# Two transformer layers on one core: index products, key search and first output split moved

**Profile.** The page is one execution under the profiler, slowest core; times in us unless marked ns, Lnnn a source line. Parts: engine busy times, 40 slices in busy tenths (PEclk is TensorE's granted clock), DMA queues, the critical chain, the costliest instruction groups (busy, mean ns, idle before and its releaser), DMA issues.

```text
span 1261.1 us, 23016 instructions
## 1 busy us (share of the span) xinstructions
PE 1177.6 (93%) x8942; PEld 1117.5 (89%) x8942; DVE 879.3 (70%) x1540; ACT 660.1 (52%) x1008; POOL 84.9 (7%) x79
## 2 busy tenths in 40 slices
PE   6999889999989999999988999999999889899996
PEld 6998788889989999999976899999998768899996
DVE  5775764366557887777666678877766676788875
ACT  5773123145445655557554556555566446556553
POOL 0064231020001000000000010000000000000000
PEclk9999579899999999999988999999999989999998
DMA  9431100254344555546312245555473123455541
GB/s 364 167 129 66 35 35 17 68 167 138 130 166 156 201 200 197 192 155 207 110 67 68 101 159 205 199 191 200 148 230 105 46 68 134 151 200 200 200 166 50
DMA packets 37680, 182.40 MB, mean 145 GB/s; under 512 B 4320, under 2 KB 4592, under 8 KB 29296
## 3 DMA queue, kind: packets, MB, share of 16 engines
q1 hardware_dynamic: 36896, 178.63, 40.1%
q0 software_dynamic: 720, 2.88, 0.7%
HBM read 180.45 MB, written 1.05 MB: 144 GB/s over the span
## 4 chain that ended last, share of the span: by engine, by line
PE 64%; issue 17%; DVE 13%; ACT 4%; DMA 1%; POOL 1%; SPq 0%; DVEq 0%; POOLq 0%; ACTq 0%
PE ps L644 17%; PE ps L645 16%; PE ps L646 16%; DVE w_lo L1985 4%; ACT w_hi L1466 2%; PE ps L1314 1%; DVE arena L2568 1%; PE ps L1053 1%; DMA raw<-in_ffn_b 1%; PE ps L1340 1%; PE ps L1154 1%; PE ps L1165 1%; POOL stat L1860 1%; DVE arena L2597 1%; PE ps L1327 1%
## 5 line engine op out<-in xcount | busy, mean ns | idle before, releaser
L1985 DVE TENSOR_TENSOR w_lo<-raw,w_hi 128x1024 fp32r<-128x1024 f32 (+4 forms) x243 | 383.4, 1586 | 110.7 <-ACT w_hi L1466 110.4
L644 PE MATMUL ps<-hT_hi,w_hi 128*128 128x256 f32 x1408 | 399.7, 284 | 16.5 <-DVE w_lo L1985 9.6
L645 PE MATMUL ps<-hT_lo,w_hi 128*128 128x256 f32 x1408 | 395.5, 281 | 0.0
L646 PE MATMUL ps<-hT_hi,w_lo 128*128 128x256 f32 x1408 | 395.1, 281 | 0.0
L1466 ACT ACTIVATE w_hi<-raw 128x1024 fp32r<-128x1024 f32 (+4 forms) x243 | 325.3, 1345 | 123.3 <-PE ps L646 113.1
L644 PEld LDWEIGHTS ps<-hT_hi,w_hi 128*128 128x128 f32 x1408 | 270.5, 192 | 21.9 <-issue 9.7
L645 PEld LDWEIGHTS ps<-hT_lo,w_hi 128*128 128x128 f32 x1408 | 269.0, 191 | 0.0
L646 PEld LDWEIGHTS ps<-hT_hi,w_lo 128*128 128x128 f32 x1408 | 268.9, 191 | 0.0
L644 PE MATMUL ps<-w_hi,hT_hi 128*128 128x378 f32 (+2 forms) x448 | 159.9, 357 | 15.4 <-DVE w_lo L1985 11.9
L644 PE MATMUL ps<-a_hi,w_hi 128*128 128x256 f32 x560 | 157.4, 281 | 0.7 <-DVE a_lo L2118 0.7
L646 PE MATMUL ps<-a_hi,w_lo 128*128 128x256 f32 x560 | 156.3, 279 | 0.0
(11 more groups left out here) (344 smaller groups left out, 1340.1 us busy)
## 6 DMA issues: line engine op xcount, KB each, us to landing
raw<-in_ffn_b SPq DMA_DIRECT2D x63, 1024.0 KB, 5.6
raw<-in_ffn_b SPq DMA_DIRECT2D x63, 512.0 KB, 3.7
raw<-in_win SPq DMA_DIRECT2D x32, 756.0 KB, 4.4
raw<-in_win SPq DMA_DIRECT2D x20, 776.0 KB, 6.1
raw<-in_wo SPq DMA_DIRECT2D x24, 512.0 KB, 4.2
raw<-in_wk SPq DMA_DIRECT2D x8, 512.0 KB, 3.8
raw<-in_wv SPq DMA_DIRECT2D x8, 512.0 KB, 4.3
raw<-in_wout SPq DMA_DIRECT2D x8, 512.0 KB, 4.5
```

The lines of the kernel that those rows point to most:

```text
L644: pe.matmul(out, a_hi_, b_hi, start=start, stop=False)
L645: pe.matmul(out, a_hi_, b_lo, start=False, stop=False)
L646: return pe.matmul(out, a_lo_, b_hi, start=False, stop=stop)
L1985: dve.tensor_tensor(w_lo[:, slot, lo:hi], raw[:, slot, lo:hi], w_hi[:, slot, lo:hi].bitcast(F32), ALU.subtract).then_inc(lo_done[part], 1)
```

**Starting point.**

| | before |
|---|---|
| time, median of 3 runs | 1268.61 us (1263.98 to 1275.47) |
| the profiled execution's own time | 1262.91 us |
| its span in the profile | 1261.1 us |
| granted TensorE clock, mean | 0.961 |
| TensorE (PE) busy | 1177.6 us, 93% |
| VectorE (DVE) busy | 879.3 us, 70% |
| ScalarE (ACT) busy | 660.1 us, 52% |
| chain that ended last | PE 64%, issue 17%, DVE 13%, ACT 4% |

**Task.**

```python
for l in range(2):
    z = rms_norm(x, g_attn[l]) @ w_in[l]              # 256 x 3016
    c_q, c_kv, k_pe, z_dil, z_dsa, z_qi, z_ki, z_wi = split(z)
    o_a = mla_attention(c_q, c_kv, k_pe, ...)         # 4 heads; norms the latents, then w_uq and w_ukv
    o_b = dilated_attention(...)                      # 8 heads
    # 4 heads; the indexer picks the keys of each query:
    dots = einsum('bqhd,bsd->bqhs', q_idx, k_idx)     # 8 index heads of width 32
    score = einsum('bqhs,bqh->bqs', relu(dots), w_idx)
    score = where(causal, score, -inf)
    sel = top_k(score, 64)                            # softmax over the 64 kept keys
    x = x + concat(o_a, o_b, o_c) @ w_o[l]
    u = causal_dwconv(rms_norm(x, g_ffn[l]) @ w_up[l], ...)
    x = x + (silu(gate) * up) @ w_down[l]
```

**Change tried.** The two index products `dots(0)` and `dots(1)` go from behind chunk 4 and inside chunk 5 to inside chunk 3 and behind it, and with them their ReLU on ScalarE and the scores on VectorE (`score_of`). The transposes of the latents go from behind chunk 3 to inside chunk 4, and `latent_up` from inside chunk 4 to behind it. The passes of the key search are laid out by hand: four behind the rotations of `between(4)`, three each in steps 0 and 1, one in each of steps 2 to 9; before, one and two in turn over steps 0 to 11. The first chunk of the output weights is split in steps 3 and 5 and no longer ahead of step 2; the later ones follow at steps 7 to 20. `score` and `dsa_mask` get other places in the buffer. `output` can make its eight products in two parts, but every call makes both.

```diff
         p_sb, pT = area(6912, 3, 2, T), area(8448, 2, 2, T)
-        dsa_mask, score = area(6144, TT, T), (area(6656, T), area(9472, T))
+        dsa_mask, score = area(10240, TT, T), (area(9984, T), area(9472, T))
...
-        LAYER_SPLITS = {7: (1, 0), 8: (2, 0), 9: (1, 1), 10: (2, 1), 12: (3, 0), 14: (3, 1), 16: (4, 0), 18: (4, 1)}
+        LAYER_SPLITS = {3: (0, 0), 5: (0, 1), 7: (1, 0), 9: (1, 1), 10: (2, 0), 12: (2, 1), 14: (3, 0), 16: (3, 1), 18: (4, 0), 20: (4, 1)}
         LAYER_EARLY = 7
-        TOPK_AT = [2 * (TOPK // 8 + 1) * i // 12 for i in range(13)]
+        TOPK_OF = {"heads": 4, 0: 3, 1: 3, 2: 1, 3: 1, 4: 1, 5: 1, 6: 1, 7: 1, 8: 1, 9: 1}
+        assert sum(TOPK_OF.values()) == 2 * (TOPK // 8 + 1)
         GROUPS = [(4 * g, t) for t in range(TT) for g in range(2)] + [(8 + 4 * g, t) for t in range(TT) for g in range(2)] + [(16, t) for t in range(TT)]
...
-            def output(c0, k, o_hi=None, o_lo=None):
+            def output(c0, k, parts=(0, 1), o_hi=None, o_lo=None):
...
                 o_hi, o_lo = (hT_hi[:, k], hT_lo[:, k]) if o_hi is None else (o_hi, o_lo)
-                chunk(c0 + i, kk)
-                for j in range(KT):
+                if 0 in parts:
+                    chunk(c0 + i, kk)
+                for j in range(4 * parts[0], 4 * parts[-1] + 4):
                     ins = mm3(ps[:, j // 2, j % 2 * T:j % 2 * T + T], hi[:, kk, j * P:(j + 1) * P], lo[:, kk, j * P:(j + 1) * P],
...
                         ins.then_inc(bank_done, 1)
-                ins.then_inc(used, 1)
+                if 1 in parts:
+                    ins.then_inc(used, 1)
...
                     pe.wait_ge(l_["dve_lat"], 2 * (l + 1))
-                    pe.wait_ge(n_copied, row_no(N_MID))
                     for t in range(TT):
...
-                    pe.wait_ge(l_["act_up"] if t == 0 else l_["act_relu"], 2 * (l + 1) if t == 0 else 2 * l + 1)
+                    if t == 0:
+                        pe.wait_ge(l_["act_ix"], 2 * (l + 1))
+                        pe.wait_ge(n_copied, row_no(N_MID))
+                    else:
+                        pe.wait_ge(l_["act_relu"], 2 * l + 1)
                     for h in range(8):
...
                         pe.wait_ge(at_ol, 4 + 8 * l + j + 1)
-                        output(b + IN2_CHUNKS, j, o_of(hT_hi, a_hi, j), o_of(hT_lo, a_lo, j))
+                        output(b + IN2_CHUNKS, j, (0, 1), o_of(hT_hi, a_hi, j), o_of(hT_lo, a_lo, j))
...
                     if i == 3:
-                        pe.wait_ge(l_["dve_n"], l + 1)
-                        for t in range(TT):
-                            pe.wait_ge(l_["act_ix"], 2 * l + t + 1)
-                            for j in range(3):
-                                ins = pe.transpose(ps[:, 4 + t, j * P:(j + 1) * P], z[:, t, YCQ + j * P:YCQ + (j + 1) * P], ident)
-                            ins.then_inc(l_["pe_lat"], 1)
+                        dots(1)
                     if i == 4:
-                        dots(0)
+                        latent_up()
                     if i == 5:
-                        pe.wait_ge(l_["act_relu"], 2 * l + 2)
                         pe.wait_ge(l_["dve_mq"], l + 1)
...
-                    if (i, quarter_) == (4, 2):
-                        latent_up()
-                    if (i, quarter_) == (5, 2):
-                        dots(1)
+                    if (i, quarter_) == (3, 2):
+                        dots(0)
+                    if (i, quarter_) == (4, 1):
+                        pe.wait_ge(l_["dve_n"], l + 1)
+                        pe.wait_ge(l_["act_relu"], 2 * l + 2)
+                        for t in range(TT):
+                            for j in range(3):
+                                ins = pe.transpose(ps[:, 4 + t, j * P:(j + 1) * P], z[:, t, YCQ + j * P:YCQ + (j + 1) * P], ident)
+                            ins.then_inc(l_["pe_lat"], 1)
                     if (i, quarter_) == (6, 1):
...
-            def columns(c0, n, cols, k, between=None):
+            def columns(c0, n, cols, k, between=None, own=False):
                 def out(i, slot):
...
                     ins.then_inc(z_out, 1)
-                section(act, c0, n, 0 if between else 2, 0 if between else n - 2, split, out, between=between)
+                section(act, c0, n, 0 if between else 2, 0 if between else n - 2,
+                        (lambda c, slot, size: split(c, slot, size) if c < c0 + n else None) if own else split, out, between=between)
...
                                              ACT.Copy), l_["act_ix"])
+                        relu(0)
+                        relu(1)
                     if i == 3:
...
                             s(act.activation(z[:, t, 0:256].rearrange("p (h c) -> p h c", c=64), kv[:, :, 64:128], ACT.Copy), l_["act_up"])
-                    if i == 4:
-                        relu(0)
-                        relu(1)
                     if i == 5:
...
                             step(n)
-                columns(b, IN2_CHUNKS, IN2_COLS, k, between)
+                columns(b, IN2_CHUNKS, IN2_COLS, k, between, own=True)
                 for i in range(LAYER_EARLY, LAYER_STEPS):
...
+                found = [0]
+
+                def best_of(place_):
+
+                    for _ in range(TOPK_OF.get(place_, 0)):
+                        best_keys(found[0])
+                        found[0] += 1
+
                 def step(i):
...
                         split_part(wo + c, c % 2, chunk_size(wo + c), part)
-                    for at in range(TOPK_AT[i], TOPK_AT[i + 1]) if i < 12 else ():
-                        best_keys(at)
+                    best_of(i)
...
                     if i == 2:
+                        if l == 0:
+                            copy_row(N_MID)
                         dve.wait_ge(l_["act_ss"], 4 * (l + 1))
...
                         s(ins, l_["dve_n"])
-                        if l == 0:
-                            copy_row(N_MID)
+                        score_of(0)
                     if i == 3:
...
                             s.fence()
+                        score_of(1)
                     if i == 4:
...
                         latent_heads()
-                        score_of(0)
+                        best_of("heads")
                     if i == 5:
...
                         step(1)
-                        score_of(1)
                     if i == 6:
...
                 mean(N_MID + 2 * l)
-                section(dve, b, IN2_CHUNKS, 1, 1, lambda c, slot, size: split(c, slot, size) if c > b + 2 else None,
+                section(dve, b, IN2_CHUNKS, 1, 1, lambda c, slot, size: split(c, slot, size) if b + 2 < c < wo else None,
                         lambda i, slot: None, between=between)
...
                     step(i)
```

**After the run.** The edit saved 1.0% of the run time.

| | before | after |
|---|---|---|
| time, median | 1266.38 us (1263.98 to 1275.47, 4 runs) | 1252.65 us (1248.61 to 1260.27, 4 runs) |
| ratio | | 0.9896, 95% interval 0.9852 to 0.9939 |
| profiled execution, its span | 1262.91, 1261.1 us | 1260.27, 1258.5 us |
| granted clock, mean | 0.961 | 0.964 |

What follows compares the result with a forecast made beforehand. TensorE was taken to bound the kernel, running dry twice a layer. First gap 11 plus second gap 10 minus late latents 3 made 18 us, rounded down to 17 for scatter: 1252 us, range 1239 to 1266.

Steps and rivals of the forecast that it cites:

- the second gap: TensorE idle during steps 7 to 11: five fewer search passes and one split fewer give 5 us a layer, clock included.
- The first gap: TensorE idle ahead of step 2: moving scores and split off VectorE gives some 6 us in layer one, 5 in two.
- The late latents: Behind chunk 5: `latent_up` ends later, rotations start some 3 us later, TensorE may wait 1 to 2 us in both layers.
- The slower way: Inside chunks 5 and 6: ScalarE's splits fall behind, 8 us a layer lost, second gap stays: 1276 us; chance slower 0.09.

**Why the total was right, and which of its terms were not.**

The forecast was 1252 us, and 1252.65 was measured. That the two are less than 1 us apart is luck: the direction and the second gap were right, two other terms were far off. The two layers explain 9.1 of the 13 us of the ratio; the profiles show no other stage in which the change could act, and the ratio's interval (8 to 19 us) holds the 9.1.

**The main cause is the new place of the output splits.** Put alone into the kernel of before it takes 7.7 us off the two layers, and the kernel goes from 1263.18 to 1255.18 us (ratio 0.9923, 0.9892 to 0.9953); with the splits alone put back the changed kernel took 1264.31 us, 0.9971 of before (0.9932 to 1.0011). It works in two places: no split stands ahead of step 2, where the softmax of the third attention step waits for VectorE (2.3 us a layer), and one fewer stands between steps 7 and 12 (2.1 and 1.6 us). The index products and latents moved alone cost 2.3 us, and beside the new splits 285.3 - 282.0 = 3.3 us. The key search, moved on top of both, brings 285.3 - 280.6 = 4.7 us. Together: -7.7 + 3.3 - 4.7 = -9.1 us. The new splits and the new search without the other part were not run; one pass of that search layout, in step 1, reads the 256-wide scores and needs them sooner.

**TensorE runs dry twice in a layer, ahead of step 2 and between steps 7 and 12, and both gaps follow VectorE: right.** Its wait for a transposed softmax fell from 11.1 to 4.8 us and from 9.6 to 4.8.

**The first gap would give 11 us for both layers, idle time and clock: wrong, and the step that failed.** I took the gap behind chunk 6 as time that vanishes when VectorE comes sooner. VectorE was in time, the gap closed and the clock stayed at 1.00, but TensorE itself came later. Its scores of step 2, the first work behind chunk 6, before and after:

```profile
641.77 0.61 PE L1314 MATMUL ps<-arena 96*128 96x128 f32 x4
```

```profile
646.97 0.61 PE L1320 MATMUL ps<-arena 96*128 96x128 f32 x4
```

They start 641.77 - 583.61 = 58.2 us into the layer before and 646.97 - 585.16 = 61.8 after, 3.6 us later, of which 2.3 are the new wait behind chunk 5. Step 2 on VectorE started at 62.5 us in the first layer and 63.2 in the second, before and after alike. What is left of this term is 1.3 and 0.2 us in steps 2 to 7, 1.5 us and not 11. The move of the index products and latents undid it: with the new splits alone step 2 started at 60.2 and 61.0 us, with that move beside them, the search still as before, at 62.4 and 63.2.

**The late latents would cost 3 us for both layers: too small.** The direction and the place, behind chunk 5, were right, and the wait was 2.3 us a layer, a little over the 1 to 2 us forecast. With the latent products on TensorE moved back inside chunk 4 the layers took 6.9 us less, so this order cost 6.9 us, not 3: step 2 came 1.0 and 2.8 us later for it (in the second layer a stretch of lower clock, 0.90 and 0.89 from 964 to 980 us, followed the wait), and steps 7 to 12 were 1.5 us a layer longer. Against the 3.3 us that index products and latents cost together, this leaves a gain for the index products themselves, some 3.6 us by that difference, an estimate, since it takes the two parts as adding up. The reason given, ScalarE making the next split and the eviction of chunk 4 only behind the latents, fits the chain of waits of the changed kernel:

```profile
623.34 1.36 ACT w_hi L1471
624.72 1.40 DVE w_lo L1990
...
626.37 1.73 DVE w_lo L1990
628.10 0.34 DVE arena L2222
```

The rotations (L2222) start behind both parts of a split, 628.10 - 585.16 = 42.9 us into the layer; before they started at 620.24 us, 36.6 us into it. They came 6.3 us later, where some 3 were forecast.

**The second gap would give 10 us: nearly right.** Steps 7 to 12 take 4.3 and 3.6 us less, 7.9 in sum. Both causes named for it hold: with the search alone put back 2.1 and 2.0 us of it were lost again, with the splits alone put back 2.8 and 2.9. Their weights were not as forecast. Five search passes, 4.5 of the 6 us that were to come off VectorE in a layer, gave 2; one split, 1.2 us of VectorE's own time, gave 1.6 to 2.9. VectorE also waits there, 2.06 us in one split of the changed kernel, for ScalarE's part of it. The low clock was halved and did not go. From 680 us it was 0.78 before and 0.79 after, and in the next 8 us, before and then after:

```profile
688.00:696.00 8.00, 7.91 (x50) 6.67 (x49) 6.22 (x22) 3.65 (x12) 0.00 (x0) 0.79 0.22 69
```

```profile
688.00:696.00 8.00, 8.00 (x61) 6.39 (x60) 4.12 (x14) 3.94 (x12) 0.00 (x0) 1.00 0.19 65
```

**The sum.** 11 + 10 - 3 = 18 was forecast; the layers gave 9.1, the ratio 13. The 1.5 and 7.9 us already carry the cost of the late latents. Taken apart, with 3.8 us of that cost in the start of step 2 and 3.0 in steps 7 to 12, the three terms measured 5.3, 10.9 and -6.9: the first gap half of its forecast, the second a little over it, the cost more than twice. The point was taken from the time of before that stood then, 1268.61 us; its median over the runs of the comparison is 1266.38. Two errors helped the total: that base, and some 4 us of the ratio that no stage of the profiles accounts for, which may be scatter.

**The slower way, ScalarE falling behind so that TensorE runs dry inside the chunks and loses clock there, 8 us a layer:** a part of it came, the 2.3 us behind chunk 5 and, in the second layer, the lower clock behind them, with what followed 6.9 us in both layers together; the second gap did not stay.

**What to carry to other kernels.**

A gap on the bounding engine is a difference of two arrival times. Before counting it as gain, follow both: what makes the late engine sooner, and whether the same edit makes the bounding engine later. Where several engines run a chain step by step, a piece of other work costs its length, and what it waits for, in a step that the chain bounds, and nothing in a step in which the bounding engine is busy with something else; here taking the first two splits from ahead of step 2 into steps 3 and 5, and the later ones back with them, gave most of the gain. In a change of several parts, measure each part alone and each part taken away; here one part of three was a loss, hidden by the other two, and one more run points to a single line of it, the place of the latent products.

**What the runs showed of the hardware.**

The same TensorE code ran at two paces at one granted clock. Busy time in 100 us of the last feed-forward part, before:

```profile
1120.00:1220.00 100.00, 100.00 (x885) 100.00 (x884) 80.44 (x116) 59.64 (x77) 0.00 (x0) 1.00 0.56 201
```

and after:

```profile
1120.00:1220.00 100.00, 100.00 (x851) 100.00 (x850) 77.86 (x109) 56.48 (x73) 0.00 (x0) 1.00 0.52 189
```

TensorE has no idle time in either and the clock is 1.00 in both, but 885 matmuls are recorded against 851, 113 and 117.5 ns for each, and the whole part takes 182.7 and 187.8 us. The page "TensorE: Matmul & The Clock Gate" of the Trainium skill, Part 1, gives N / 2.4 GHz + 2.5 ns from start to start at full clock, an estimate of 109 ns for these 256 columns. The faster pace is 4 ns over that, the slower one 8. In the profiles of the six experiments this part took 181.1 to 182.9 us and the first layer's feed-forward part 191.8 to 193.7, against 197.5 and 197.3 in the profiles of before and after. So a stage of some 190 us can be 5 us longer in one execution with nothing changed in it. That is over half of what this change is worth in the layers, and with 1.5 us more ahead of the layers it is why the two profiled spans are 2.6 us apart while the medians are 13.7. What sets the pace was not found.

A wait of TensorE can also cost more than its length: with the waits behind chunk 5 cut from 2.3 us to 0.4 and 0.2, 4.0 us in sum, the layers became 6.9 us shorter. And a stretch of lower clock costs by what falls into it. With the latent products back inside chunk 4 it fell into steps 7 to 11 (0.90 and 0.88 from 664 to 680 us), where VectorE and ScalarE make the chain, and these steps took 18.2 us, no longer than in the changed kernel at 1.00 up to 680 us. In the changed kernel it fell on an output product (0.79 from 680 us), and the step that waits for this product took 4.0 us and not 2.5.
